# Nine products on dead data taken out of the second norm of a decoder layer

### What is the reference?

```python
def reference(x, mem, w_in, ..., ln3_g, ln3_b):
    for l in range(DEPTH):
        ...
        mix = (gates[:, :, 0] * y_sb + gates[:, :, 1] * y_ret) @ w_mix_o[l]
        x = layer_norm(DN_ALPHA * x + mix, ln1_g[l], ln1_b[l])

        xa = memory_cross_attention(x, mem, w_mem_q[l], w_mem_kv[l], w_mem_o[l])
        x = layer_norm(DN_ALPHA * x + xa, ln2_g[l], ln2_b[l])      # the second norm

        f = x @ w_ffn_in[l]
        ff = (jax.nn.silu(f[..., :FFN_HIDDEN]) * f[..., FFN_HIDDEN:]) @ w_ffn_out[l]
        x = layer_norm(DN_ALPHA * x + ff, ln3_g[l], ln3_b[l])
    return x
```

### Which lines change?

The eight products in front of the first turn of x2 and the one between the first and the second turn are removed, with their two constants. The eighteen at the start of the kernel stay. Nothing else moves.

```diff
-WARM_START, WARM_NORM, WARM_TURN = 18, 8, 1
+WARM_START = 18
...
             finish_pieces(MEM_O_BANKS, [(ta_hi[:, k, :], ta_lo[:, k, :], "mem_o", k) for k in range(KT - 3, KT)])
 
-            keep_warm(WARM_NORM, 0, ta_hi[:, 0, :], ta_hi[:, 0:4, :])
-
             def turn_x2(n):
                 pe.wait_ge(ln_done, 3 + n)
                 turn("x2", n, x2[:, quarter(n)], 2)
 
             turn_x2(0)
-            keep_warm(WARM_TURN, 0, ta_hi[:, 0, :], ta_hi[:, 0:4, :])
             turn_x2(1)
```

### Where does the old version spend its time?

How to read it: one execution, slowest core, us unless ns; L and a number is a source line. 1 busy time by engine, 2 the same in 40 slices (tenths; PEclk the granted TensorE clock), 3 DMA queues, 4 the chain that set the end, 5 groups by cost and what they waited for, 6 DMA issues and landing times.

```text
span 491.6 us, 6407 instructions; the slowest of 8 cores (490.9 to 491.6 us)
## 1 busy us (share of the span) xinstructions
PE 480.9 (98%) x2447; PEld 400.6 (81%) x2447; DVE 362.6 (74%) x439; ACT 279.0 (57%) x360; POOL 24.6 (5%) x14
## 2 busy tenths in 40 slices
PE   8999999999999999999999999999999999999994
PEld 6888888888888888887888798898889778888883
DVE  3659874378555544847769789899866899999865
ACT  4544122368454353734657865749755498779641
POOL 0000000000000000120110910000000000000000
PEclk9999999999999999999999999999999999999999
DMA  8998401288577299820110899999998999999921
GB/s 232 321 329 289 130 0 44 86 247 263 180 219 207 86 261 292 234 76 34 44 44 0 222 328 318 307 339 307 339 308 238 330 326 334 315 331 331 322 100 43
DMA packets 30414, 107.59 MB, mean 219 GB/s; under 512 B 3504, under 2 KB 3888, under 8 KB 30384
## 3 DMA queue, kind: packets, MB, share of 16 engines
q1 hardware_dynamic: 30096, 106.66, 69.0%
q10 hardware_dynamic: 288, 0.52, 0.3%
HBM read 106.64 MB, written 0.52 MB: 218 GB/s over the span
## 4 chain that ended last, share of the span: by engine, by line
PE 91%; DVE 5%; DMA 1%; issue 1%; ACT 1%; ACTq 0%; DVEq 0%
PE ps L519 88%; PE ps L584 3%; DVE lo_first L1219 1%; DMA raw_first<-stream 1%; DVE stats L1465 1%; ACT w_hi L996 1%; DVE mq L1479 0%; DVE mq L1474 0%; DVE mq L1461 0%; DVE x L1461 0%; DVE mix_sb L1445 0%; DVE mix L1437 0%; DVE x L1479 0%; DVE lo_window L1219 0%; DVE x L1474 0%
## 5 line engine op out<-in xcount | busy, mean ns | idle before, releaser
L1219 DVE TENSOR_TENSOR lo_first<-raw_first,w_hi 128x1024 fp32r<-128x1024 f32 (+1 forms) x85 | 101.7, 1233 | 26.5 <-ACT w_hi L996 26.3
L996 ACT ACTIVATE w_hi<-raw_first 128x1024 fp32r<-128x1024 f32 (+1 forms) x91 | 91.2, 1045 | 22.6 <-PE ps L519 14.2
L519 PE MATMUL ps<-w_hi,x_hi 128*128 128x512 f32 x208 | 70.4, 396 | 1.1 <-ACT x_hi L996 1.1
L519 PE MATMUL ps<-w_hi,x_lo 128*128 128x512 f32 x208 | 70.4, 396 | 0.0
L519 PE MATMUL ps<-lo_first,x_hi 128*128 128x512 f32 x174 | 58.8, 396 | 0.0
L519 PEld LDWEIGHTS ps<-w_hi,x_hi 128*128 128x128 f32 x208 | 39.0, 188 | 10.6 <-ACT x_hi L996 1.5
L519 PEld LDWEIGHTS ps<-w_hi,x_lo 128*128 128x128 f32 x208 | 39.1, 188 | 9.4
L519 PEld LDWEIGHTS ps<-lo_first,x_hi 128*128 128x128 f32 x174 | 32.8, 188 | 7.6
L1207 POOL TENSOR_TENSOR lo_first<-raw_first,w_hi 128x1024 fp32r<-128x1024 f32 x6 | 14.9, 2491 | 259.8 <-ACT w_hi L996 259.8
L1056 ACT ACTIVATE g_hi<-ps 128x512 fp32r<-128x512 f32 x8 | 4.8, 600 | 39.7 <-PE ps L519 39.7
L1323 DVE TENSOR_TENSOR g_lo<-ps,g_hi 128x512 fp32r<-128x512 f32 x8 | 5.5, 690 | 28.1 <-ACT g_hi L1056 28.1
(11 more groups left out here) (318 smaller groups left out, 1174.2 us busy)
## 6 DMA issues: line engine op xcount, KB each, us to landing
raw_first<-stream SPq DMA_DIRECT2D x101, 512.0 KB, 9.2
raw_mem<-stream SPq DMA_DIRECT2D x24, 512.0 KB, 18.1
raw_gates<-stream SPq DMA_DIRECT2D x19, 512.0 KB, 15.0
raw_heads<-stream SPq DMA_DIRECT2D x16, 512.0 KB, 19.2
raw_window<-stream SPq DMA_DIRECT2D x15, 512.0 KB, 17.4
raw_first<-tokens SPq DMA_DIRECT2D x8, 512.0 KB, 6.3
raw_first<-windowT SPq DMA_DIRECT2D x5, 512.0 KB, 14.2
ln_gain<-rows SPq DMA_DIRECT2D x3, 512.0 KB, 19.1
```

What stands on the lines that cost most here:

```text
L519: return pe.matmul(out, l, r, start=start, stop=stop, skip_group_check=True)
L996: act.activation(parts(i)[0], raw_as_parts(i), ACT.Copy).then_inc(hi_done, 1)
L1219: dve.tensor_tensor(lo, raw_as_parts(i), f32(hi), ALU.subtract).then_inc(lo_done, 1)
```

### What were the times without the change?

| | |
|---|---|
| time, median of 3 | 493.49 us (493.15 to 493.7) |
| the profiled execution: its own time | 493.4 us |
| its span, slowest core (5) | 491.6 us (all cores 490.9 to 491.6) |
| mean granted clock of TensorE by core | 0.995 to 0.998 |
| TensorE (PE) busy | 480.9 us, 98% |
| VectorE (DVE) busy | 362.6 us, 74% |
| ScalarE (ACT) busy | 279.0 us, 57% |
| chain that ended last: PE | 91% (products, L519: 88%) |
| TensorE's waits by the trace | DVE eps 1.1, ACT x_hi 1.1, DVE x (the turns) 0.8, issue 0.5, DVE mix 0.3 us |

### Did it help?

New time over old: 1.0045, so close to no change.

The changed kernel took 495.99 us (median of 10 executions), the kernel before 493.63 us on the same chip. The ratio is 1.0045, 95% interval 1.0034 to 1.0056, so the change costs about 2.2 us (1.7 to 2.8; each is its ratio less one, times 493.63). Three of the ten executions, above 550 us, had a lowered clock on one whole die, as some executions of the kernel before had on another chip, and are left out of the ratio. The profiled execution took 495.05 us.

The account below looks back on a forecast made before the run. VectorE was taken to bound the second norm and TensorE the FFN after it. Direct gain 0, plus 1.7 us at half clock, less 0.3 us of wait, gave 1.4 us slower: 494.9 us, range 493.4 to 496.2.

Parts of the forecast that it names:

- Taking the products out frees nothing: Second norm: VectorE, ScalarE and the transfers wait for none of the nine products, so the direct gain is 0.
- The clock falls, on at least one core: Second norm: among eight cores at least one probably goes from 2.4 to 1.2 GHz as the first FFN product begins.
- That core loses time because of the clock and not because of the rest: From the FFN's first product the fallen core's TensorE, at 1.2 GHz, sets the pace; nothing later gives the loss back.
- The clock falls 2.1 to 5.0 us after TensorE stops for good: Last norm before the change: the clock fell 5.0 us after TensorE stopped on core 5, 2.1 us on core 6.
- 3.5 us at half speed cost half, 1.7 us: Start of the FFN: some 3.5 us at half clock, estimated from the 2.1 to 5.0 us, adds 1.7 us.
- A short wait of TensorE near 395 us gives 0.3 us back: After the FFN has begun, a short TensorE wait near 395 us may take 0.3 us off the loss.
- The sum, 1.4 us on the slowest core: Whole kernel: direct gain 0, plus 1.7 us for half clock, less 0.3 us for the wait, gives 1.4 us.
- The strongest objection: Second norm: the turns break the rest, all eight cores hold the clock, time stays 493.5 us; within 0.2% had 0.33.

### Why was the prediction right in direction and range, and where it missed?

The main cause: without the dead products TensorE's granted clock falls from 1.00 to 0.50 at the start of the FFN, for 3.41 us on seven cores and 6.83 us on one in the profiled execution, and TensorE, which sets the pace there, loses 1.5 to 1.6 us for each such stretch that falls on full work. The kernel took 1.0045 times as long (1.0034 to 1.0056), about 2.2 us more.

- *Taking the products out frees nothing.* Right. The first turn of x2, TensorE's next work after the projection, starts 2.42 to 2.43 us after the projection's end on every core, with the products and without them. VectorE releases it in both.
- *The clock falls, on at least one core.* Right, and too cautious: in the profiled executions all eight cores fell with all nine out, and seven with only the ninth kept. With only the ninth taken out none fell and the time was 493.62 us against 493.33, ratio 1.0004 (0.9991 to 1.0017). So the eight hold the clock (over all executions of that kernel one core of 84 had a mean clock of 0.992, as low as cores that fell).
- *That core loses time because of the clock and not because of the rest.* Right. With the ninth alone kept, two cores of one execution rested 2.43 and 2.42 us; the one whose clock held ran the same work in 7.93 us, the one that fell in 9.48 us.
- *The clock falls 2.1 to 5.0 us after TensorE stops for good, so a rest of 2.6 us and one of 0.47 us with 0.44 us of work between them can catch a core.* The distance was right: 2.1 to 4.3 us after the end of the projection (core 0: 384.38 to 386.51; core 6: 385.04 to 389.30). The first rest was a little shorter than said, 2.42 us, since the last product of the projection ended at 385.45 us and not at 385.28. But the fall after a full stop is no measure of what rest is safe: with four of the eight products and the ninth kept, the longest rest was 1.51 us and seven of eight cores fell all the same, six of them after their first FFN product had begun. The forecast for that kernel, that all or most cores would hold, had rested on the 2.1 us and was wrong for that reason.
- *3.5 us at half speed cost half, 1.7 us.* The stretch came out well sized (3.41 us), but by luck: it was estimated from how long the clock takes to fall, and nothing in the trace before shows how long it then stays down. The price was a little high: 1.55 us. A 512-column product takes 0.235 us at the full clock, start to start (two in 0.47 us, 390.46 to 390.93 on core 5 before), and 0.43 at half (two in 0.86 us, 390.76 to 391.62 on core 0 after). That is 1.83 times, not 2. In 3.41 us fit 7.9 such products, which would take 1.86 us at full clock; 3.41 - 1.86 = 1.55. The Trainium skill, "TensorE: Matmul & The Clock Gate", section "Terms", gives the penalty as the throttled time times one minus the clock's share; an estimate by that is 1.7 us. The traces' 1.55 decides.
- *A short wait of TensorE near 395 us gives 0.3 us back.* Wrong. The wait was 0.24 us before and 0.23 after (core 5 and core 2); ScalarE's rounding of the chunk that is used next moved along, from 393.70 to 395.38 us.
- *The sum, 1.4 us on the slowest core.* Too low against 2.2 (1.7 to 2.8). Its two size errors work against each other (1.55 in place of 1.4). What was left out is that a core can be at half clock for twice as long: core 0 was for 6.83 us and lost 2.6 us. Of the seven executions in the ratio four had a core with its mean clock, 0.989, and in two of those this core was the slowest (495.5 and 494.1 us). That covers part of the 0.65 us that is missing. The rest is not explained: in three executions the slowest core had 493.8 to 494.3 us at a mean clock of 0.992 to 0.995, which fits one stretch. Single cores are late at full clock in the kernel before too, but by less (492.4 us at a mean clock of 0.996).

The section "HAM oscillation — how this bites in real kernels" of the same page of the Trainium skill tells of a kernel whose waits let TensorE's clock drop, so that each next block of products starts cold. The trace agrees for the waits of this one norm: the granted clock fell to 0.50 around the start of the FFN on eight cores of eight.

The strongest objection, that the turns break the rest and the clock holds, is answered by the runs: two turns of 0.44 us each did not save it, nor two turns, the ninth product and four more.

### What carries over to other kernels?

Products on dead data cost nothing here, where TensorE waited for another engine anyway, and removing them cost time in the work that followed. Judge such filler by the granted clock after the gap and not in it, on all cores; and don't halve it by the length of the rest that is left, because half of it may buy nothing. Here taking out the eight wide products cost 1.2 us and taking out all nine 2.2 us, and the kernel with four of the eight was no faster than the one with none of them (1.0034 with four and the ninth, 1.0024 with the ninth alone; the intervals overlap).

### What did the hardware show that was not expected?

- The fall lags behind the rest and can hit when TensorE is already working again: on core 2 after the change at 388.85 us, after the first turn (388.05); with four of the eight products kept on core 0 at 388.51 us, after the first FFN product (388.18).
- In the profiled executions with all nine products out, with the ninth alone kept, with four and the ninth kept, and with the eight narrowed to 128 columns, 29 of 32 cores had one stretch at half clock of 3.41 to 3.42 us, one had 6.83 us and two had none. No other length was seen there.
- At half the clock a 512-column product takes 1.83 times as long and not 2 times (0.43 us against 0.235, start to start).
- A core can be spared by luck: after the same rest of 2.42 to 2.43 us seven cores fell and one didn't. So a single core's trace proves neither that a gap is safe nor that it isn't.
